# A hybrid decoder layer on eight cores: the recurrent branch's gates as float32 row tiles, its preparation moved between engines

## What was changed

- The gates' block-diagonal weights are no longer split or padded with zeros: each pair of 64x64 blocks lies beside its partner in one 128-column tile (`bd`), and `gates` makes two plain float32 matmuls on 64 rows each, one on rows 0 to 63 and one on rows 64 to 127, into banks 4 and 5. Each bank then holds both gates of 64 channels; for the second the order of the two is turned, so that ScalarE reads 64 partitions at a time. The sigmoids are four a half, of 64 partitions.
- `gates` calls move: (0,0) and (0,1) inside projection ("xr", 2), (1,0) and (1,1) behind ("og", 0) and ("og", 1), ahead of ("xr", 3), (2,0) behind ("og", 2), (2,1) inside "gk", (3,0) ahead of and (3,1) inside ("k", 0).
- Softplus moves to the start of ScalarE's and VectorE's programs, ahead of x.
- Memory preparation: squares and scaled high halves by ScalarE before the first sigmoid, the rest and the sum of squares by VectorE before recurrence 0.
- Eight splits, ("xr", 3), "gk", ("k", 0), ("k", 1), ("xk", 0..3): high half by ScalarE (`round_weights`), rest by VectorE (`rest_weights`), at written places among sigmoids and recurrences. For "gk" only 32 and 16 columns of each 128 are worked on.
- VectorE does recurrence 1 ahead of the output of ("og", 2).

```diff
+BESIDE_LRU = [("xr", 3), ("gk", 0), ("k", 0), ("k", 1)] + [("xk", i) for i in range(4)]
+def by_act_and_dve(n):
+    return ORDER[n] in BESIDE_LRU or ORDER[n][0] == "out" and ORDER[n][1] < OUT_BY_POOL
 def hi_by(n):
-    return "act" if ORDER[n][0] == "out" and ORDER[n][1] < OUT_BY_POOL else "pool"
+    return "act" if by_act_and_dve(n) else "pool"
...
-            pool.memset(bd[:, :, :, :], 0.0).then_inc(s_zeroed, 1)
...
-            def memory():
...
-            def gate_weights():
...
-            def gate_input(t):
...
-            def project_window(out, n, before=None):
+            def project_window(out, n, after=None):
...
+                    if after and k in after:
+                        gates(*after[k])
...
             def gates(t, half):
...
-                pe.wait_ge(s_xcs, u + 1)
-                pe.wait_ge(s_bds, 2)
+                pe.wait_ge(s_xc, t + 1)
+                pe.wait_ge(s_bd, 64)
                 if u:
-                    pe.wait_ge(s_sig, 2 * u)
-                for g in range(2):
-                    for m, (w, h) in enumerate(((bd_hi[:, g, :, :], b["xc_hi"]), (bd_hi[:, g, :, :], b["xc_lo"]),
-                                                (bd_lo[g], b["xc_hi"]))):
-                        mm = pe.matmul(ps[:, 4 + g, :], w[:, t, :], h[:, hs], start=(m == 0), stop=(m == 2))
-                mm.then_inc(s_gate, 1)
+                    pe.wait_ge(s_sig, 4 * u)
+                for h in range(2):
+                    rows = slice(h * LRU_BLOCK, (h + 1) * LRU_BLOCK)
+                    mm = pe.matmul(ps[:, 4 + h, :], bd[rows, t, :], b["xc"][rows, hs], start=True, stop=True)
+                    mm.then_inc(s_gate, 1)
...
-            big(("xr", 2))
             pe.wait_ge(s_rstd, 2)
+            big(("xr", 2), {2: (0, 0), 5: (0, 1)})
             own(("og", 0))
-            gates(0, 0)
+            gates(1, 0)
             own(("og", 1))
-            gates(0, 1)
+            gates(1, 1)
             big(("xr", 3))
-            gates(1, 0)
             own(("og", 2))
-            gates(1, 1)
+            gates(2, 0)
...
+                if k == 3:
+                    gates(2, 1)
...
             own(("og", 3))
-            gates(2, 0)
             own(("q", 0))
-            gates(2, 1)
             own(("q", 1))
-            big(("k", 0))
             gates(3, 0)
+            big(("k", 0), {3: (3, 1)})
             gate_logits(0)
-            gates(3, 1)
             gate_logits(1)
...
+            load_table(ACT.Exp)
             act.wait_ge(s_par, 16)
+            lam = par[:, PARAMS["lru_lambda"]:PARAMS["lru_lambda"] + LRU_TILES]
+            step(act.activation(small[:, 0, :], lam, ACT.Abs))
+            step.settle()
+            act.activation(small[:, 1, :], small[:, 0, :], ACT.Exp, scale=-1.0).then_inc(s_sp, 1)
...
+            act.wait_ge(s_mem, 16)
+            act.activation(m_sq[:, :, :], mem_raw[:, :, :], ACT.Square).then_inc(s_mq, 1)
+            for k in range(KT):
+                act.activation(m_hi[:, k, :], mem_raw[:, k, :], ACT.Identity, scale=col("g_mem", k)).then_inc(s_mhi, 1)
...
+                    for h in range(2):
+
+                        act.wait_ge(s_gate, 2 * u + h + 1)
+                        for g, (name, bias) in enumerate((("ra", "b_rg_a"), ("ix", "b_rg_x"))):
+                            rows = slice(h * LRU_BLOCK, (h + 1) * LRU_BLOCK)
+                            turned = slice((g ^ h) * LRU_BLOCK, ((g ^ h) + 1) * LRU_BLOCK)
+                            act.activation(b[name][rows, hs], ps[turned, 4 + h, :], ACT.Sigmoid,
+                                           bias=col(bias, t)[rows, :]).then_inc(s_sig, 1)
+                    if u == 0:
+                        round_weights(("xr", 3))
+                    elif u == 4:
+                        round_weights(("k", 0))
...
+                for key in {0: BESIDE_LRU[1:2], 2: BESIDE_LRU[3:4], 3: BESIDE_LRU[4:]}.get(t, ()):
+                    round_weights(key)
...
             branch(1)
+            rest_weights(("xr", 3))
+            for k in range(KT):
+                dve.wait_ge(s_mhi, k + 1)
+                dve.scalar_tensor_tensor(m_lo[:, k, :], mem_raw[:, k, :], col("g_mem", k), m_hi[:, k, :].bitcast(F32),
+                                         ALU.mult, ALU.subtract).then_inc(s_mh, 1)
...
             recurrence(0)
+            rest_weights(("gk", 0))
             branch(2)
+            recurrence(1)
             evacuate_own(("og", 2), og[:, 2, :])
...
             branch(3)
+            rest_weights(("k", 0))
...
             recurrence(2)
+            rest_weights(("k", 1))
...
             recurrence(3)
+            for i in range(4):
+                rest_weights(("xk", i))
```

More of the change, by code:

```diff
@@ L449, in _ @@
                     rows = slice(h * LRU_BLOCK, (h + 1) * LRU_BLOCK)
-                    sp.dma_start(bd[rows, g, :, rows], w[h, :, :, :]).then_inc(s_bd, 16)
+                    beside = slice((g ^ h) * LRU_BLOCK, ((g ^ h) + 1) * LRU_BLOCK)
+                    sp.dma_start(bd[rows, :, beside], w[h, :, :, :]).then_inc(s_bd, 16)
             for n in range(3, N_SLOTS):
@@ L572, in _ @@
                     hi(n)
-                if n == SLOT["gk", 0]:
-                    pool.wait_ge(s_hi["pool"], HI_COUNT[n])
-                    pool.tensor_tensor(w_lo[:, SPLIT_AT[n] % SPLIT, :], raw(n)[:, :],
-                                       w_hi[:, SPLIT_AT[n] % SPLIT, :].bitcast(F32), ALU.subtract).then_inc(s_gkw, 1)
-                    pool.wait_ge(s_gkw, 1)
-                    beside, rest = (w[:, SPLIT_AT[n] % SPLIT, :].rearrange("p (k n) -> p k n", k=KT)[:, :, GK_REST:GK_ROWS]
-                                    for w in (w_hi, w_lo))
-                    pool.tensor_scalar(beside, rest.bitcast(F32), 1.0, 1.0, ALU.mult,
-                                       ALU.mult).then_inc(s_lo["pool"], 1)
-                elif lo_by(n) == "pool":
+                if lo_by(n) == "pool":
                     lo(n)
-                for stage in after.get(ORDER[n], ()):
-                    stage()
         @block.tensor
@@ L629, in big @@
                     pe.wait_ge(s_evac, u - 1)
-                project_window(main[u % 2], n).then_inc(s_big, 1)
+                project_window(main[u % 2], n, after).then_inc(s_big, 1)
             def own(key):
@@ L752, in keys @@
                 ready(n)
-                pe.wait_ge(s_mh, 1)
+                pe.wait_ge(s_mh, KT)
                 if i == 0 or i == 2:
@@ L1151, in _ @@
                 for half in range(2):
-                    act.wait_ge(s_gate, 2 * t + half + 1)
+                    u = 2 * t + half
                     if t >= 2 and half == 0:
@@ L1298, in _ @@
                 if 0 < t <= OUT_BY_POOL:
-                    round_out(t - 1)
+                    round_weights(("out", t - 1))
                 act.wait_ge(s_f, t + 1)
@@ L1694, in _ @@
                 if 0 < t <= OUT_BY_POOL:
-                    rest_out(t - 1)
+                    rest_weights(("out", t - 1))
                 dve.wait_ge(s_f, t + 1)
```

152 lines of the change are left out of this document (56 added, 96 removed).

## The program it belongs to

```python
h = rmsnorm(x, g_mix)
q, k, v, og, gk_lr, xr, xg = split(h @ w_in)
glog = log_sigmoid(gk_lr @ w_gk + b_gk) / 16
o = gla(q, k, v, glog)                    # gated linear attention
xc = causal_dwconv(xr, conv_lru_w, conv_lru_b)          # 4 taps, 512 channels
r = sigmoid(blocks(xc, w_rg_a) + b_a)     # 8 blocks of 64 x 64
i = sigmoid(blocks(xc, w_rg_x) + b_x)
log_a = -8 * r * softplus(-lru_lambda)
a = exp(log_a)
b = sqrt(-expm1(2 * log_a)) * (i * xc)    # factor 1 at token 0
hseq = scan(h_t = a_t * h_{t-1} + b_t)
y = concat(rms(o) * silu(og), hseq * gelu(xg))
x = x + y @ w_mix_out
x = x + cross_attention(rmsnorm(x), rmsnorm(mem))       # 256 memory tokens
x = x + conv_ffn(rmsnorm(x))
return rmsnorm(x)
```

## Where the time went without the edit

| | |
|---|---|
| median of 3 runs | 468.66 us (468.55 to 469.28) |
| profiled execution, slowest core (7) | 474.0 us |
| its cores | 459.2 to 474.0 us |
| PE busy | 412.9 us (87%) |
| DVE busy | 302.0 us (64%) |
| POOL busy | 268.7 us (57%) |
| ACT busy | 162.4 us (34%) |
| chain that ended last | PE 40%, DVE 35%, ACT 8%, issue 6%, POOL 5%, DMA 4% |

### Profiler output for the unedited kernel

How to read it: one execution, slowest core, us unless ns; L and a number is a source line. 1 busy time by engine, 2 the same in 40 slices (tenths; PEclk the granted TensorE clock), 3 DMA queues, 4 the chain that set the end, 5 groups by cost and what they waited for, 6 DMA issues and landing times.

```text
span 474.0 us, 6336 instructions; the slowest of 8 cores (459.2 to 474.0 us)
## 1 busy us (share of the span) xinstructions
PE 412.9 (87%) x2424; PEld 357.6 (75%) x2424; DVE 302.0 (64%) x451; ACT 162.4 (34%) x282; POOL 268.7 (57%) x173
## 2 busy tenths in 40 slices
PE   5999996399989809999999999999969969698964
PEld 4689885167658809999897987999957959587953
DVE  1986994999988998223243014224785867767884
ACT  3772024717294013322131204143233233324224
POOL 3996699461993931870019557803942837463660
PEclk9999999689979957999999988888876868779978
DMA  7974331006123730101799995067863957849001
GB/s 171 333 244 138 122 134 50 39 2 220 32 101 99 257 134 0 46 1 36 233 290 328 349 338 203 1 212 248 294 248 109 288 201 228 299 146 327 22 1 44
DMA packets 23069, 77.86 MB, mean 164 GB/s; under 512 B 3680, under 2 KB 4096, under 8 KB 22912
## 3 DMA queue, kind: packets, MB, share of 16 engines
q1 hardware_dynamic: 22176, 74.59, 47.6%
q10 hardware_dynamic: 864, 2.88, 2.0%
HBM read 76.94 MB, written 0.52 MB: 163 GB/s over the span
## 4 chain that ended last, share of the span: by engine, by line
PE 40%; DVE 35%; ACT 8%; issue 6%; POOL 5%; DMA 4%; SPq 1%; DVEq 0%; ACTq 0%; POOLq 0%
PE ps L613 11%; PE ps L811 4%; DVE f_lo L1673 4%; DVE lru_xc L1377 4%; DVE conv L1683 4%; PE ps L956 3%; PE ps L677 3%; DVE bsum L1482 3%; PE ps L1050 3%; DMA raw_gla<-wstream 3%; DVE conv L1686 3%; PE ps L621 3%; ACT w_hi L1119 2%; POOL w_lo L486 2%; ACT conv L1294 2%
## 5 line engine op out<-in xcount | busy, mean ns | idle before, releaser
L486 POOL TENSOR_TENSOR w_lo<-raw_own,w_hi 128x1024 fp32r<-128x1024 f32 x29 | 77.0, 2657 | 2.4
L481 POOL TENSOR_SCALAR w_hi<-raw_gla 128x1024 fp32r<-128x1024 f32 x20 | 24.1, 1203 | 86.1 <-DMA raw_gla<-wstream 39.8
L481 POOL TENSOR_SCALAR w_hi<-raw_own 128x1024 fp32r<-128x1024 f32 x30 | 39.6, 1319 | 52.4 <-PE ps L603 19.1
L486 POOL TENSOR_TENSOR w_lo<-raw_gla,w_hi 128x1024 fp32r<-128x1024 f32 x20 | 50.1, 2507 | 1.7
L613 PEld LDWEIGHTS ps<-ht,raw_h 128*128 128x128 f32 x208 | 29.4, 223 | 1.1 <-issue 0.4
L613 PE MATMUL ps<-ht,raw_h 128*128 128x130 f32 x208 | 29.6, 308 | 0.0
L1294 ACT ACTIVATE conv<-gate,par 128x128 f32<-128x128 f32 x22 | 10.9, 494 | 51.5 <-DVE gate L1679 51.5
L1683 DVE SCALAR_TENSOR_TENSOR conv<-gate,par,conv 128x128 f32<-128x128 f32 x22 | 18.2, 827 | 13.9 <-ACT conv L1294 13.9
L1050 PE MATMUL ps<-w_hi,ht_hi 128*128 128x512 f32 (+1 forms) x48 | 22.2, 463 | 0.0
L613 PE MATMUL ps<-h_own,raw_h 128*128 128x130 f32 x64 | 10.5, 341 | 13.4 <-ACT vT L1193 13.4
L1673 DVE TENSOR_TENSOR f_lo<-f_new,f_hi 128x128 fp32r<-128x128 f32 x22 | 20.8, 945 | 1.8 <-ACT f_hi L1304 1.8
(11 more groups left out here) (291 smaller groups left out, 1228.5 us busy)
## 6 DMA issues: line engine op xcount, KB each, us to landing
raw_own<-wstream SPq DMA_DIRECT2D x54, 512.0 KB, 6.1
raw_gla<-wstream SPq DMA_DIRECT2D x39, 512.0 KB, 7.5
raw_h<-wstream SPq DMA_DIRECT2D x28, 512.0 KB, 6.5
x<-xT SPq DMA_DIRECT2D x7, 512.0 KB, 10.8
raw_own<-xtok SPq DMA_DIRECT2D x7, 512.0 KB, 4.0
raw_h<-wstream ACTq DMA_DIRECT2D x4, 512.0 KB, 7.2
mem_raw<-memT SPq DMA_DIRECT2D x1, 1024.0 KB, 5.8
raw_own<-wstream SPq DMA_DIRECT2D x2, 384.0 KB, 8.8
```

Source lines behind the costliest of these rows:

```text
L481: pool.tensor_scalar(w_hi[:, i % SPLIT, :], raw(n)[:, :], 1.0, 1.0, ALU.mult, ALU.mult).then_inc(s_hi["pool"], 1)
L486: pool.tensor_tensor(w_lo[:, SPLIT_AT[n] % SPLIT, :], raw(n)[:, :], w_hi[:, SPLIT_AT[n] % SPLIT, :].bitcast(F32), ALU.subtract).then_inc(s ...
```

## On the chip

Run time went down by 3.9%.

The changed kernel takes 451.22 us (median of 4 runs, 449.32 to 457.5) against 468.97 (468.55 to 469.43): ratio 0.9612, 95% interval 0.9581 to 0.9643. The forecast was 452.0 in 446 to 459. Some runs of every kernel are slower, with a lower granted clock on some of the cores; the medians here count all runs, the ratio and its interval leave those runs out. The profiled execution of after is one of 449.32 us, with a span of 447.6 on its slowest core, core 6; all rows of after are of that core unless another is named.

A forecast was written before the change was run, and what follows sets the result against it. Bound: a chain through VectorE, waiting for whole GpSimd instructions, then TensorE, up to the prefix sums. Their end moves from 172.1 to 155.7: 474.0 - 16.4 = 457.6, less 5.3 for the median 452.3, said as 452.0; range 446 to 459.

The forecast's parts named there:

- Start, memory, softplus: Kernel start: early softplus takes 4.8 us, ScalarE's memory work is done by 46 to 52; nothing charged.
- First tanh: Tile 0's tanh on ScalarE starts near 60.3 us instead of 76.98, after four sigmoids a half at 0.58 each.
- my three records: TensorE gate call: the two row tiles overlap only partly, costing three matmul records, 1.3 us.
- Rival 1: TensorE gates: row tiles do not overlap, five gates at 1.9 us, 3.0 more, 455 us; chance 0.12.
- rival 2: TensorE gates: row tiles overlap fully, 0.9 us each, 450 us; chance 0.09.
- The new stall: TensorE waits 4.9 us at gates (1,1), ahead of ("xr", 3), for ScalarE; 3.7 us charged for a slowed clock.
- TensorE to the end of ("k", 1): TensorE's work from 70.4 us: 57.5, with the clock 61.2, ending ("k", 1) at 131.6 instead of 149.56.
- VectorE last: Before the sums, VectorE's recurrence 3, four rests and two reciprocals end at 134.5, later than TensorE's 131.6.
- Sums: Prefix sums on VectorE run from 140.1 to 155.7 instead of ending at 172.1, partly beside GpSimd's five splits.
- charged nothing: Everything behind the prefix sums, 302 us, moves along with them and costs nothing extra.
- rival 5: Gain given back behind the sums: a worse draw in the long rest costs 4 to 10 us, 456 to 462; chance 0.06.
- Rivals 3, 4, 6 and 7: VectorE long by itself (456.5, 0.05); late split loads (456, 0.08); TensorE staying slow (506, 0.03); no change (0.02).

The follow-up runs named there:

- experiment 2: Changed kernel with both matmuls of each gate on rows 0 to 63, so they can't run side by side; 462.41 us, ratio to before 0.9726.
- experiment 1: Changed kernel with gates (1,1) moved inside projection ("xr", 3); 452.04 us, and 467.19 us in a repeat beside the unaltered changed kernel at 459.50.
- experiment 4: Kernel before with only softplus moved to the start; 471.94 us beside 474.23 of before.
- xt_held: Changed kernel with GpSimd's third split held until VectorE has made the levels that follow the sums; 461.36 us against 459.50 of the changed kernel.
- experiments 8 and 9: Changed kernel with gates at their old places in TensorE's order: all of them, 482.06 us, then only the last tile's, 472.47 us.

## Review

### Why the prediction was right, and where its steps were off

The number held: 451.22 against 452.0. The gain of the stage was understood; that the whole came out within 1 us was luck, as the last steps show. By its steps:

- **Start, memory, softplus: as forecast.** Softplus ran at 0.20 us a step from 3.53, and projection ("xr", 2) started no later for it (45.8 us by the median of the cores, 45.6 before). The memory's load was there at 37.5, square and copies took 5.1 us on ScalarE. The memory's rest and sum on VectorE took 3.25 and 3.71 us where 2.5 each were put down, in time all the same.
- **First tanh**: 60.3 forecast with the projection at 47.3, that is 13.0 us behind it; measured 13.7. A sigmoid on 64 partitions follows the last after 0.71 us, not 0.58, eight times.
- **Gate call**: 1.3 forecast, 1.06 measured, between full overlap (0.9) and my three records. Rival 1 falls by experiment 2 (1.91 in the same view when serial), rival 2 is nearer than I had it.
- **The new stall**: forecast 4.9, measured 5.62. Its charge for the clock was 3.7; the call and the projection behind it took 2.08 + 12.37 where 1.06 + 11.0 is full speed: 2.4.
- **TensorE to the end of ("k", 1)**: forecast 61.2 us from the stall's end, measured 64.3 on core 6. The forecast's own terms add up to 58.5 and not to 57.5, so it should have said 62.2, and all that hangs on it 1 us later, some 453 in the end. Beyond that, the sums over the memory (1.74 against 1.0) and ("k", 1) itself (13.49 against 11.0) took 3.2 us more, part of it made up for by the cheaper calls and clock behind the stall: with no stall before them the clock stood at 0.50 for some 6.7 us, on cores 1, 5 and 6; on the other five it stayed full. No step of mine held that.
- **VectorE last**: the step that said VectorE would be later than TensorE there is right on five cores (on core 2 the last reciprocal starts at 132.68 and kk1 at 132.70), and on cores 1, 5 and 6 TensorE is last, behind its half clock. Relative to the projection's start, kk1 was forecast at 87.2 and measured at 87.4.
- **Sums**: forecast from 140.1 to 155.7 (15.6 us), measured 139.8 to 156.7 (16.9) on core 6, as long as before. GpSimd's splits start with the end of ("k", 1), so they ended at 154.2, not 152.8, and by the forecast's own rates (0.56 sums per us beside them, 0.32 us each after) that gives 8 and 8 sums, 17.0 us. On the five cores where ("k", 1) ran at full clock the sums took 16.1. Counted from the start of ("xr", 2) their end was forecast at 108.4 and came at 107.4 to 108.3 on these five and at 110.7 to 111.1 on cores 1, 5 and 6.
- **After the sums: "charged nothing"** is the step that missed. On the slowest cores the rest was 474.0 - 173.5 = 300.5 us before and 447.6 - 158.1 = 289.5 after, and 9.8 of these 11.0 us are the attention part (87.5 and 77.7). This is rival 5 with the other sign: in the profile of before two pairs of cores ran the attention part at 0.81 of full clock, in that of after none.
- **Why the number held all the same.** For the profiled execution the forecast was 457.6 us, and its slowest core took 447.6. The forecast of the median then took off 5.3, by which the profile of before had lain above its runs, but the profile of after lies 3.6 below its own. Most of both offsets is which pairs were down, and they cancel: that is luck. In experiment 1 the same kernel had a median of 459.50 beside 480.51 of before, 21.0 less and not 17.75. What the profiles show is the 15 to 16.5 us of the stage; how much of the remainder is the change's can't be told.
- **Rivals 3, 4, 6 and 7** fall: a recurrence takes 6.5 us with GpSimd idle and the sums 7.31 with it held; GpSimd's five splits follow one another from 134.26 to 154.16 without a wait for a load; TensorE's clock was back at full from 75 us on, some 5 us behind the stall; the end moved. The Trainium skill ("SBUF — State Buffer", "SBUF: two separate sides") describes the pair of ports that VectorE and GpSimd share as a lock held for the whole instruction; the 10.35 us conv, and the sums at 16.90 and 7.31, agree. By the Trainium skill ("SBUF — State Buffer", "Who interferes with whom") a reduction doesn't contend for it on this chip; with GpSimd idle it took 3.71 us, beside its splits, in experiment 4, 3.65, which agrees too.
- **What the working did not weigh** is what each part is worth. It followed the chain at its front, where softplus stood, and gave the gates' places a line in the timetable. The runs say: softplus alone 5.8 of 16.5 us in the old kernel, but at most some 1.3 in the new; row overlap 6.3; GpSimd's splits 2.5 to 3.9; places 11.2, of which 7.9 at the last tile. They add to more than the whole, so the parts are not independent of each other.

What stays open: why a pair of cores goes down in one execution and not in another, and why xt_held's cores 6 and 7 were down already at 175 us; and why the clock halves around ("k", 1) on three cores and not on five, with TensorE busy all the time. The memory preparation back on GpSimd in the changed kernel was not tried; that it matters there is argued from experiment 4, not shown.

### What to carry to other kernels

Where one engine feeds another through a short chain of tiles, look at the last tile first: whatever waits for it has no cover left, while the first tile's delay is partly absorbed (experiments 8 and 9). Put work that VectorE waits for beside an idle GpSimd, and move all of GpSimd's long instructions away from it, not one. Compare variants by marks of their own stage, core by core, and take a second profile of one kernel to learn how far the marks scatter; a gain there can vanish in a later, fully busy stage, and then only the total tells what the kernel is worth.

### What the runs showed of the hardware that was not expected

- Two float32 row tiles of 64 rows by 512 columns, two records each, take 1.06 us together and 1.91 on the same rows in the chain of waits (1.13 and 1.98 in the timeline). The Trainium skill ("TensorE: Matmul & The Clock Gate", Part 3) lets matmuls of different row groups run side by side; the pair gained 0.85 us of the 0.95 that a full overlap would bring, an estimate by half of 1.91.
- A sigmoid over 64 partitions and 512 columns starts 0.71 us after the last, where the old ones over 128 partitions did so after 0.58. It is 0.71 whether or not the bank read and the half change from one to the next.
- TensorE's granted clock fell on a fully busy engine in two ways. In pairs of neighbouring cores it went to a steady 0.81, which made the attention part 6 to 13 us longer. Around ("k", 1) it went to half clock, 0.50, for some 6.7 us on single cores (1, 5 and 6), which made that projection 2.5 us longer.
